# Where the residual is added, who takes the last norm's statistics, and the order of work in the third expert of a one-core decoder layer

**Trace summary.** One profiled execution on the slowest core, in us unless ns is written; L12 is line 12 of the kernel. 1 busy time (PEld: TensorE's weight loads), 2 busy tenths in 40 slices (PEclk: granted clock), 3 DMA queues, 4 the chain that ended last, 5 costly groups with the idle time before them and its releaser, 6 DMA issues.

```text
span 1450.8 us, 24482 instructions
## 1 busy us (share of the span) xinstructions
PE 1339.8 (92%) x10124; PEld 661.5 (46%) x10124; DVE 569.4 (39%) x895; ACT 285.4 (20%) x596; POOL 98.1 (7%) x206
## 2 busy tenths in 40 slices
PE   6997999988999799999999999999989999999994
PEld 5996888885776433333322332233323332233221
DVE  2985898777533632132122212222132212221224
ACT  4765554454120100000000000000000000000002
POOL 1000000110300000000000000000000000000002
PEclk9999999998899899999999999999999999999998
DMA  8797898969689999999999999999999999999992
GB/s 225 277 392 230 277 322 300 290 224 332 226 321 376 396 371 386 428 428 428 429 427 428 428 429 427 429 427 427 428 429 429 428 428 428 429 428 427 428 427 87
DMA packets 105825, 539.54 MB, mean 372 GB/s; under 512 B 11036, under 2 KB 74124, under 8 KB 78052
## 3 DMA queue, kind: packets, MB, share of 16 engines
q1 hardware_dynamic: 95008, 523.82, 89.4%
q10 hardware_dynamic: 9508, 10.76, 2.5%
q0 software_dynamic: 1264, 4.35, 1.0%
HBM read 522.53 MB, written 60.56 MB: 402 GB/s over the span
## 4 chain that ended last, share of the span: by engine, by line
PE 50%; DMA 41%; DVE 5%; ACT 2%; issue 1%; POOL 0%; SPq 0%; DVEq 0%; ACTq 0%; POOLq 0%
DMA wmh<-in_w_down_dram 40%; PE psum L2196 10%; PE psum L2177 9%; PE psum L1943 4%; PE psum L1744 3%; PE psum L1745 3%; PE psum L1746 3%; PE psum L1738 3%; PE psum L2163 2%; PE psum L2104 2%; PE psum L2215 1%; DMA x_tok<-in_x_sample_dram 1%; PE psum L2220 1%; PE psum L1837 1%; PE psum L1841 1%
## 5 line engine op out<-in xcount | busy, mean ns | idle before, releaser
L2177 PE MATMUL psum<-wnat,xst 128*32 128x512 f32 x1920 | 211.5, 592 | 0.0
L1657 DVE STREAM_TRANSPOSE hturn<-psum 128x1024 f32<-128x1024 f32 x32 | 40.0, 1250 | 402.1 <-PE psum L2177 402.1
L1744 PE MATMUL psum<-xh,wh 128*128 128x264 f32 x464 | 140.0, 302 | 6.5 <-DVE wlow L1110 6.0
L2196 PE MATMUL psum<-wmh,hst 128*64 128x512 f32 x512 | 116.5, 597 | 28.6 <-DMA wmh<-in_w_down_dram 27.7
L1746 PE MATMUL psum<-xh,wlow 128*128 128x264 f32 x464 | 133.6, 288 | 0.0
L1745 PE MATMUL psum<-xl,wh 128*128 128x264 f32 x464 | 133.4, 288 | 0.0
L2177 PEld LDWEIGHTS psum<-wnat,xst 128*32 128x32 f32 x1920 | 62.4, 110 | 143.6 <-issue 137.3
L2196 PE MATMUL psum<-whm,hst 128*64 128x512 f32 x496 | 113.3, 598 | 14.8 <-DMA whm<-in_w_down_dram 14.8
L1048 ACT ACTIVATE sg<-hb 128x512 f32<-128x512 f32 x32 | 20.2, 630 | 531.5 <-DVE hb L1666 531.5
L2177 PE MATMUL psum<-wmh,xst 128*32 128x512 f32 x1024 | 118.1, 602 | 0.0
L2177 PE MATMUL psum<-wmx,xst 128*32 128x512 f32 x992 | 112.1, 592 | 0.0
(11 more groups left out here) (414 smaller groups left out, 1526.9 us busy)
## 6 DMA issues: line engine op xcount, KB each, us to landing
wnat<-in_w_gate_up_dram SPq DMA_DIRECT2D x62, 2048.0 KB, 23.5
wmh<-in_w_gate_up_dram SPq DMA_DIRECT2D x32, 2048.0 KB, 20.5
wmh<-in_w_down_dram SPq DMA_DIRECT2D x32, 2048.0 KB, 25.5
wmx<-in_w_gate_up_dram SPq DMA_DIRECT2D x31, 2048.0 KB, 22.0
whm<-in_w_down_dram SPq DMA_DIRECT2D x31, 2048.0 KB, 25.5
wraw<-in_w_in_dram SPq DMA_DIRECT2D x37, 1024.0 KB, 8.8
out_dram<-in_cache_kv_w_dram SPq DMA_DIRECT2D x32, 1023.5 KB, 8.1
hs<-in_state_ssm_dram SPq DMA_DIRECT2D x8, 1024.0 KB, 10.8
```

What stands on the lines that cost most here:

```text
L1657: v.transpose(hturn[:, :].rearrange("p (f c i) -> p f c i", c=4, i=QW), psum[:, at:at + 2, :].rearrange("p h (f i c) -> p (h f) c i", c=4, ...
L1744: mm(out, hi[:, k, :], xh[:, k, :], start=(k == 0), stop=False)
L2177: last = mm(bank[at + h][q * QW:(q + 1) * QW, :], x_rows[:, h, k, :], w[:, q, :, :, :], start=(k == 0), stop=(k == KT - 1))
L2196: last = mm(bank[2][BLK * half:BLK * half + BLK, :], hst[:, k, :, :].rearrange("p h r -> p (h r)"), w[:, col:col + 512], start=(k == 0), s ...
```

**Timings so far.**

| what | before |
|---|---|
| time, median of 3 runs (lowest to highest) | 1454.04 us (1454.02 to 1454.33) |
| the profiled execution: time; its span | 1452.48 us; 1450.8 us |
| mean granted TensorE clock | 0.976 |
| busy share of PE, DVE, ACT, POOL | 92%, 39%, 20%, 7% |
| HBM traffic over the span | 402 GB/s |
| chain that ended last: PE, DMA, DVE, ACT | 50%, 41%, 5%, 2% |

**Reference program.**

```python
def layer_norm(x, g, b): ...                      # over the 1024 columns of a row
x1 = layer_norm(ALPHA * x + mix, ln1_g, ln1_b)
x2 = layer_norm(ALPHA * x1 + moe_ffn(x1, ...), ln2_g, ln2_b)

# moe_ffn, for each expert e and the rows that chose it
h = x[tok] @ w_gate_up[e] + b_gate_up[e]
gate, up = minimum(h[:, :D_FF], 7), clip(h[:, D_FF:], -7, 7)
hmid = (up + 1.0) * (gate * sigmoid(1.702 * gate))
y[tok] += (hmid @ w_down[e] + b_down[e]) * g[tok]
```

**Change tried.**

- PE adds ALPHA * x1 to the sums in PSUM, by products with a scaled identity, once in the middle of the expert loop, where it adds the bias. ACT writes that identity over `strict`.
- The final combine does the prompt halves first and the samples last. DVE takes the statistics of the first prompt half from PSUM, ACT those of the second, by sums of the values and of the squares.
- The sample rows are normalised by DVE in one pass over 40 partitions, the two column halves in partitions 0 to 7 and 32 to 39; ACT exchanges the statistics between the two groups. Norm weights in that layout (`lns`) are loaded ahead, and the store is two transfers. POOL has no part in it. A square root on ACT stands ahead of the last expert's output copy.
- Block 2 is written out too, and the first combine with the gate rows behind it stands after two of its four gate and up chunks.
- The last quarter of the last down weights comes in two pieces.

```diff
-            for i in range(2):
-                sp.dma_start(quarter[:, 2 * i:2 * i + 2, :], wdn[bass.ds(last, 1), 512:1024, :].rearrange(
-                    "e (p a) n -> p (e a) n", a=4)[:, 2 * i:2 * i + 2, :]).then_inc(S(f"moe_last{i}"), 16)
+            for i, c in enumerate((slice(0, 2), slice(2, 3), slice(3, 4))):
+                sp.dma_start(quarter[:, c, :], wdn[bass.ds(last, 1), 512:1024, :].rearrange(
+                    "e (p a) n -> p (e a) n", a=4)[:, c, :]).then_inc(S(f"moe_last{i}"), 16)
...
-            rows_ = x1[0:TS, 2, :]
-            pool.wait_ge(S("ysamp_ready"), 3)
-            pool.wait_ge(S("ln2_in"), 32)
-            g.tensor_tensor(rows_, yjunk[:, :], ysamp[:, :], ALU.add).then_inc(stage("ysum_ready"), 1)
-            pool.wait_ge(*reached("ynorm_ready"))
-            own.then(g.tensor_tensor(rows_, rows_, lnp[0:TS, 0, :], ALU.mult))
-            g.tensor_tensor(rows_, rows_, lnp[0:TS, 1, :], ALU.add).then_inc(stage("ysamp_done"), 1)
...
+            for i, row in enumerate((ln2_g, ln2_b)):
+                for half, (at, n) in enumerate(((0, QW), (QW, TS))):
+                    act.dma_start(lns[at:at + n, i, :], row[:, 512 * half:512 * half + 512].broadcast_to([n, 512])).then_inc(
+                        S("ln2_in"), 16)
             act.wait_ge(*reached("gmT_psum"))
             a.activation(gmT[:, :], bank[3][0:NE, 0:T], ACT.Copy).then_inc(stage("gmT_ready"), 1)
-
+            act.wait_ge(*reached("rank_psum"))
+            a.activation(strict[:, :], ident[:, :], ACT.Copy, scale=ALPHA).then_inc(stage("eye_ready"), 1)
...
+            a.activation(sums[:, 0:1], ident[0:TS, 0:1], ACT.Sqrt)
             act.wait_ge(S("chunk_used"), PAIR * nblk)
             a.activation(orow[:, :], bank[2], ACT.Copy).then_inc(S("orow_ready"), 1)
 
-
-            rows_, s = x1[0:TS, 2, :], sums
-            a.activation(yjunk[:, :], rows_, ACT.Copy, scale=ALPHA).then_inc(S("ysamp_ready"), 1)
-            act.wait_ge(S("sums_done"), 1)
+            st, both = lnst[:, 1, :], psum[:, 5:7, :].rearrange("p h n -> p (h n)")
+            act.wait_ge(S("sums_done"), 2)
+            own.then(a.activation(hturn[:, :], both, ACT.Copy, accum_out=st[:, 0:1]))
+            own.then(a.activation(st[:, 12:13], st[:, 0:1], ACT.Copy, scale=-1.0 / D))
+            deviation(0, 3)
+            own.then(a.activation(hturn[:, :], both, ACT.Square, bias=st[:, 12:13], accum_out=st[:, 1:2]))
+            own.then(a.activation(st[:, 14:15], st[:, 1:2], ACT.Copy, scale=1.0 / D, bias=EPS))
+            a.activation(st[:, 14:15], st[:, 14:15], ACT.Sqrt).then_inc(S("std_done"), 1)
+            act.wait_ge(*reached("yst_ready"))
+            a.activation(lnst[QW:QW + TS, 2, 6:12], lnst[0:TS, 2, 0:6], ACT.Copy)
+            a.activation(lnst[0:TS, 2, 6:12], lnst[QW:QW + TS, 2, 0:6], ACT.Copy).then_inc(stage("yswap_ready"), 1)
+            deviation(2, 4, QW + TS)
+            act.wait_ge(S("y_ready"), 5)
             for half in range(2):
-                a.activation(ysamp[:, 512 * half:512 * half + 512], bank[7][QW * half:QW * half + TS, :],
-                             ACT.Copy).then_inc(S("ysamp_ready"), 1)
-            deviation(0, 3)
-            act.wait_ge(*reached("ysum_ready"))
-            own.then(a.activation(yjunk[:, :], rows_, ACT.Copy, accum_out=s[:, 0:1]))
-            own.then(a.activation(s[:, 1:2], s[:, 0:1], ACT.Copy, scale=-1.0 / D))
-            own.then(a.activation(yjunk[:, :], rows_, ACT.Square, bias=s[:, 1:2], accum_out=s[:, 3:4]))
-            own.then(a.activation(s[:, 3:4], s[:, 3:4], ACT.Copy, scale=1.0 / D, bias=EPS))
-            a.activation(s[:, 4:5], s[:, 3:4], ACT.Sqrt).then_inc(stage("ystd_ready"), 1)
-            deviation(1, 4)
-            act.wait_ge(*reached("yrstd_ready"))
-            own.then(a.activation(s[:, 2:3], s[:, 1:2], ACT.Copy, scale=s[:, 5:6]))
-            a.activation(rows_, rows_, ACT.Identity, bias=s[:, 2:3], scale=s[:, 5:6]).then_inc(stage("ynorm_ready"), 1)
-            act.wait_ge(*reached("ysamp_done"))
-            act.dma_start(y_sample.rearrange("b s d -> (b s) d"), rows_).then_inc(S("ys_out"), 16)
-            act.wait_ge(S("ys_out"), 16)
+                act.dma_start(y_sample.rearrange("b s d -> (b s) d")[:, 512 * half:512 * half + 512],
+                              ysamp[QW * half:QW * half + TS, :]).then_inc(S("ys_out"), 16)
+            act.wait_ge(S("ys_out"), 32)
...
-            dve.wait_ge(S("ln2_in"), 32)
-            for t in range(2):
-                dve.wait_ge(S("sums_done"), 2 + t)
+            dve.wait_ge(S("ln2_in"), 96)
+            both = QW + TS
+            own.then(v.memset(lnst[0:both, 2, 0:12], 0.0))
+
+            def less_mean(t, op):
                 for half in range(2):
                     cols = slice(512 * half, 512 * half + 512)
-                    own.then(v.scalar_tensor_tensor(out=x1[:, t, cols], in0=x1[:, t, cols], scalar=ALPHA,
-                                                    in1=bank[3 + 2 * t + half], op0=ALU.mult, op1=ALU.add))
-                    last = v.bn_stats(lnst[:, t, 6 * half:6 * half + 6], x1[:, t, cols])
-                own.then(last)
-                if t == 1:
-                    dve.wait_ge(*reached("ystd_ready"))
-                    v.reciprocal(sums[:, 5:6], sums[:, 4:5]).then_inc(stage("yrstd_ready"), 1)
-                statistics(t, 3 + t)
-                scaled_rows(t, 3 + t, "y_ready")
+                    last = v.scalar_tensor_tensor(out=x1[:, t, cols], in0=bank[3 + 2 * t + half], scalar=lnst[:, t, 12:13],
+                                                  in1=lnp[:, 0, cols], op0=op, op1=ALU.mult)
+                return last
+
+            def last_rows(t):
+                for half in range(2):
+                    cols = slice(512 * half, 512 * half + 512)
+                    v.scalar_tensor_tensor(out=x1[:, t, cols], in0=x1[:, t, cols], scalar=lnst[:, t, 14:15],
+                                           in1=lnp[:, 1, cols], op0=ALU.mult, op1=ALU.add).then_inc(S("y_ready"), 1)
+
+            dve.wait_ge(S("sums_done"), 1)
+            for half in range(2):
+                last = v.bn_stats(lnst[:, 0, 6 * half:6 * half + 6], bank[3 + half])
+            own.then(last)
+            statistics(0, 3)
+            own.then(less_mean(0, ALU.subtract))
+            one_over(3, 0)
+            last_rows(0)
+            dve.wait_ge(S("sums_done"), 3)
+            v.bn_stats(lnst[0:both, 2, 0:6], bank[7][0:both, :]).then_inc(stage("yst_ready"), 1)
+            dve.wait_ge(S("std_done"), GROUPS + 4 + 1)
+            own.then(less_mean(1, ALU.add))
+            one_over(4, 1)
+            dve.wait_ge(*reached("yswap_ready"))
+            st = lnst[0:both, 2, :]
+            own.then(v.bn_aggr(st[:, 12:14], st[:, 0:12]))
+            v.tensor_scalar(st[:, 14:15], st[:, 13:14], EPS, None, ALU.add).then_inc(S("var_ready"), 1)
+            last_rows(1)
+            own.then(v.scalar_tensor_tensor(out=ysamp[:, :], in0=bank[7][0:both, :], scalar=st[:, 12:13], in1=lns[:, 0, :],
+                                            op0=ALU.subtract, op1=ALU.mult))
+            one_over(5, 2, both)
+            v.scalar_tensor_tensor(out=ysamp[:, :], in0=ysamp[:, :], scalar=st[:, 14:15], in1=lns[:, 1, :], op0=ALU.mult,
+                                   op1=ALU.add).then_inc(S("y_ready"), 1)
...
+                pe.wait_ge(*reached("eye_ready"))
+                for t in range(2):
+                    for half in range(2):
+                        mm(bank[3 + 2 * t + half], strict[:, :], x1[:, t, 512 * half:512 * half + 512], start=False,
+                           stop=False)
+                for half in range(2):
+                    mm(bank[7][QW * half:QW * half + TS, :], strict[0:TS, 0:TS], x1[0:TS, 2, 512 * half:512 * half + 512],
+                       start=False, stop=False)
...
-                    in_halves = final and j == DN_CH - 1
-                    if not in_halves:
+                    in_pieces = final and j == DN_CH - 1
+                    if not in_pieces:
                         moe_landed(pe, m0 + j, rep)
                     w = moe_slot(m0 + j).rearrange("p a n -> p (a n)")
                     for c in range(4):
-                        if in_halves and c % 2 == 0:
-                            pe.wait_ge(S(f"moe_last{c // 2}"), 16)
+                        if in_pieces and c != 1:
+                            pe.wait_ge(S(f"moe_last{max(c - 1, 0)}"), 16)
...
-                if final:
-                    mm(bank[7][0:BLK, :], gsam[:, :], orow[:, :], start=False, stop=True).then_inc(S("sums_done"), 1)
                 for t in range(2):
                     for half in range(2):
                         rows_ = slice(BLK * half, BLK * half + BLK)
@@ -2216,8 +2225,9 @@
                                   stop=final)
                     if final:
                         last.then_inc(S("sums_done"), 1)
-                if not final:
```

(31 more changed lines are left out.)

**Predicted.** The tail after the last weights and the experts' weight stream (about 428 GB/s) were taken to bound the kernel: 1454.0 - 6.1 (tail) - 1.6 (start) = 1446.3 us, range 1443.8 to 1449.8.

**Effect.** New time over old: 0.9946, so faster.

| what | before | after |
|---|---|---|
| time, median of 5 runs (lowest to highest) | 1454.04 us (1452.51 to 1455.95) | 1445.99 us (1445.05 to 1447.27) |
| ratio after / before, 95% interval | | 0.9946 (0.9931 to 0.9960) |
| span of the profiled execution | 1450.8 us | 1445.2 us |
| first expert product, start | 507.01 | 508.05 |
| final combine, start | 1429.99 | 1431.33 |

A forecast was written before the change was run, and what follows sets the result against it.

The forecast's parts named there:

- The tail: one chain on VectorE: Behind the final combine: thirteen VectorE operations (9.1 us), seven tiny ones (1.6 us), two stores; 6.1 us less.
- ScalarE's statistics would be ready in time: In the tail: ScalarE's statistics of the second prompt half run beside VectorE's chain, done when VectorE asks.
- The third expert: At the experts' start: half its products ahead of the combine restart the weight stream 2.5 us sooner; net 1.6 us.
- the later holes: In the weight stream: the moved combine opens a smaller hole two chunks later, about 0.9 us.
- The residual in mid-loop: In the middle of the expert loop: six TensorE products add 3.0 us once, hidden by queued chunks; counted as nothing.
- The last chunk in pieces: At the last down weights: splitting the last chunk into pieces was counted as nothing.
- the start's 1.6 us: At the experts' start: the net gain of the third expert's new order, carried to the end by the weight stream.

**Why the prediction was right, and where one of its steps failed.**

The main cause of the 8.05 us (ratio 0.9946, 0.9931 to 0.9960) is the shorter tail behind the last weights: from the start of the final combine to the end of the span it took 20.81 us before and 13.87 after. With the new tail alone, and the order in the third expert as before, the kernel was as fast as with the whole change: ratio 0.9947 (0.9933 to 0.9960), tail 13.93 us.

- **The tail: one chain on VectorE, 6.1 us shorter.** The mechanism was right, the size a little small: 6.94 us. The chain ended 11.4 us behind the start of the final combine, not 11.9, since operations of 512 columns one behind the other started 0.61 to 0.67 us apart, not 0.69 to 0.71, and the tiny operations took 1.2 us in all, not 1.6; the two stores needed 2.43 us to the end, not 2.8. Given back one at a time, the parts are: the prompt residual added by VectorE again, 2.57 us; the second half's statistics on VectorE, 1.61 us; the last two operations on GpSimd, as far as the kernel before tells it when they move to VectorE, 1.98 us. These come from different kernels and need not add up; the remaining 0.8 us were not taken apart.
- **ScalarE's statistics would be ready in time.** Right: ready 1.3 us before VectorE used them.
- **The third expert: 1.6 us, carried to the end by the weight stream.** This step failed. With that order alone the ratio was 0.9995 (0.9986 to 1.0005), and from the first expert product to the final combine five kernels with the new order (this one and variants of it) took 923.03 us in the mean, three with the old order 923.05. The first products did start 2.5 us sooner. But the later holes were put at 0.9 us and took some 1.7: the mean of a chunk's parts was 2.4 us ahead at the first chunk behind the hole and 0.7 us ahead 16 chunks on, not 1.6. And the prediction carried that mean to the end, as if a chunk were one thing.
- **The residual in mid-loop: 3.0 us of TensorE, nothing for the end.** The conclusion held and the size did not. The products were priced like those of the combine, of which two run side by side over 64 rows each (eight records in 1.99 us); these go over 128 rows, one at a time, and would take some 4.6 us at full clock (an estimate from the two figures that follow). They took 6.3 us, because the granted clock was half for about 3.4 us, which cost 1.7 us; the kernel before had the same 1.7 us on the weights' products behind the bias. Leaving the residual out gave 0.9950 (0.9936 to 0.9964), no faster. But this was not always hidden: in one profile, with about 7 us at half clock, the stream fell to 164 GB/s for 3 us and 0.9 us was lost; in another, with about 10 us at half clock and only the samples' residual in mid-loop, 0.7 us.
- **The last chunk in pieces: nothing.** Held: from the landing of the last weights to the start of the final combine it is 8.78 us before and 8.72 after.

That the sum, 1446.3 us, came so near to 1445.99 is in part luck: the tail's gain was put 0.8 us too small and the start's 1.6 us too large. With 6.94 us for the tail and nothing for the start it would have been 1447.1 us, inside the range of 1443.8 to 1449.8 all the same. The new tail alone measured 7.7 us by its ratio and 6.88 us by its trace; the 0.8 us between the two is within the interval of about +-2 us, and no cause is claimed for it.

**What to carry to other kernels.**

When a kernel ends in a chain of short operations on one engine, count that chain operation by operation, and move out of it what can be done earlier (a residual added into the accumulator in mid-loop) or beside it (statistics of one part on another engine): the first gave back 2.57 us for four operations that take 2.49, the second 1.61 us. A hole in a saturated stream need not be worth its mean: look at when the last part of a transfer lands, since lagging parts can use the hole to catch up.

**What the runs showed of the hardware.**

- Two VectorE operations with both inputs in SBUF took 3.50 us when GpSimd began to work on SBUF during the first of them, and 1.42 us with GpSimd idle; an operation of VectorE with one input in PSUM kept its 0.69 us beside a GpSimd operation of 2.35 us. The Trainium skill, in SBUF — State Buffer, section "SBUF: two separate sides", describes a port pair that the two engines lock against each other for an operation's length, also for VectorE operations with two SBUF inputs against a GpSimd operation that reads SBUF; both times agree.
- TensorE's granted clock fell to half (1.2 GHz) in mid-loop although the engine was busy all the time: at the end of the bias products (over 32 rows) or just behind it, for about 3.4 us in five of eight profiles and about 7 us in one; from the middle of them, for about 10 us in one; and not at all in the kernel with the third expert's order alone.
- At full clock, products of 4-byte data with 512 columns over rows 0 to 63 and 64 to 127 started in pairs, 7 ns apart, and eight records took 1.99 us; over all 128 rows, into the same 128 partitions, one started every 0.43 us.
- Statistics of 512 columns and 128 rows cost VectorE 0.69 us by their records, from PSUM as from SBUF; two from PSUM behind one another started 0.61 us apart. A sum over 1024 columns by ScalarE from PSUM took 1.02 us and 0.19 us to read its accumulator.
- The 16 parts of one 2 MB transfer landed between 0.6 and 3.8 us apart in a stream of about 428 GB/s.
